# Attention core: the order of the score products, and the sinks held as a column of the scores

## The diff under test

The scores of unit u+2 are issued on TensorE behind the turning of unit u and ahead of the values of unit u-1, and they wait for a new signal, scores_read, that says the banks have been read. On VectorE a unit begins with the reciprocal for unit u, then comes the scaling and the statistics of unit u+2 ("least"), then the output of unit u-1 ("weigh"). The scores are kept with the sign turned: the mask holds +1e30, the smallest value is sought, and the exponential has scale -1 and that smallest value as its bias. The sink, negated once before the units, stands as column 256 of each row of the four score buffers, so the one reduction and the four exponentials have 257 columns and deal with it. Gone from each unit are three small operations on the statistics (L1377 to L1379), the exponential of the sink (L1417) and the addition (L1397). There are four score buffers in place of two, and scores and exponentials lie at other addresses.

```diff
@@ -1261,28 +1261,29 @@
 def attention_core(m, qk, v, gate, turned):
 
 
-
     nc = m.nc
     NQ = QW // P
+    W = 2 * P + 1
     with ExitStack() as c:
         sem = lambda n: m.sem(c, n)
         mask = m.at(93, "att_mask", [P, 2 * P])
         sinks = m.at(94, "att_sinks", [P, QH])
-        s = m.at(95, "att_s", [P, 2, 4, 2 * P])
-        p = m.at(103, "att_p", [P, 2, 4, 2 * P])
         pt = m.at(111, "att_pt", [P, 2, 4, 2 * P])
-        stat = m.at(119, "att_stat", [P, 2, 8, 4])
+        stat = m.at(119, "att_stat", [P, 2, 2, 4])
         rden = m.at(119.5, "att_rden", [P, 4, 4])
         o = m.at(120, "att_ov", [P, 2, 4 * AD])
+        s = m.at(H_AT, "att_s", [P, 4, 4, W + 3])
+        p = m.at(H_AT + 17, "att_p", [P, 2, 4, W + 3])
         sink_loaded, mask_made, turn_done, turn_read = (sem("att_sink_loaded"), sem("att_mask_made"),
                                                         sem("att_turn_done"), sem("att_turn_read"))
-        scores_done, stat_ready, exp_done, pt_done, pt_ready, pv_done, out_ready = (
-            sem("att_scores_done"), sem("att_stat_ready"), sem("att_exp_done"), sem("att_pt_done"),
+        scores_done, scores_read, stat_ready, exp_done, pt_done, pt_ready, pv_done, out_ready = (
+            sem("att_scores_done"), sem("att_scores_read"), sem("att_stat_ready"), sem("att_exp_done"), sem("att_pt_done"),
             sem("att_pt_ready"), sem("att_pv_done"), sem("att_out_ready"))
         units = [(n, jj) for n in range(TT) for jj in range(4)]
         N = len(units)
         NT = (QW + KVW) // P
         lo_of = lambda n: P if n == 0 else 0
+        halves_of = lambda n: (1,) if n == 0 else (0, 1)
         block = c.enter_context(nc.Block())
 
         @block.sync
@@ -1294,13 +1295,55 @@
             pool.memset(mask[:, :], 0.0).then_inc(mask_made, 1)
             pool.wait_ge(mask_made, 1)
 
-            pool.affine_select(out=mask[:, 0:P], in_=mask[:, 0:P], compare_op=ALU.is_gt, fill=-1e30, base=0,
+            pool.affine_select(out=mask[:, 0:P], in_=mask[:, 0:P], compare_op=ALU.is_gt, fill=1e30, base=0,
                                pattern=[[1, P]], channel_multiplier=-1)
-            pool.affine_select(out=mask[:, P:], in_=mask[:, P:], compare_op=ALU.is_ge, fill=-1e30, base=0,
+            pool.affine_select(out=mask[:, P:], in_=mask[:, P:], compare_op=ALU.is_ge, fill=1e30, base=0,
                                pattern=[[-1, P]], channel_multiplier=1).then_inc(mask_made, 1)
 
         @block.tensor
         def _(pe):
+            def scores(u):
+                n, jj = units[u]
+                if u >= 2:
+                    pe.wait_ge(scores_read, u - 1)
+                lo = lo_of(n)
+                for x in range(2):
+                    j = 2 * jj + x
+                    for b in range(2):
+                        part = slice(64 * b, 64 * b + 64)
+                        mm = pe.matmul(m.banks[2 * (u % 2) + b][:, x * 256 + lo:(x + 1) * 256],
+                                       turned[part, j, n * P:(n + 1) * P],
+                                       turned[part, NQ + j // 4, (n - 1) * P + lo:(n + 1) * P],
+                                       start=True, stop=True)
+                mm.then_inc(scores_done, 1)
+
+            def turn(u):
+                n, jj = units[u]
+                pe.wait_ge(exp_done, u + 1)
+                if u >= 1:
+                    pe.wait_ge(pt_ready, u)
+                for half in halves_of(n):
+                    for q in range(4):
+                        mm = pe.transpose(m.banks[4 + half][:, q * P:(q + 1) * P],
+                                          p[:, u % 2, q, half * P:(half + 1) * P], m.ident[:, :])
+                mm.then_inc(pt_done, 1)
+
+            def values(u):
+                n, jj = units[u]
+                pe.wait_ge(pt_ready, u + 1)
+                if u >= 2:
+                    pe.wait_ge(out_ready, u - 1)
+                halves = halves_of(n)
+                for q in range(4):
+                    x, b = q // 2, q % 2
+                    kv = 2 * ((2 * jj + x) // 4) + b
+                    for half in halves:
+                        mm = pe.matmul(m.banks[6 + u % 2][:, q * AD:(q + 1) * AD],
+                                       pt[:, u % 2, q, half * P:(half + 1) * P],
+                                       v[:, n - 1 + half, kv * AD:(kv + 1) * AD],
+                                       start=(half == halves[0]), stop=(half == 1))
+                mm.then_inc(pv_done, 1)
+
             for j in range(NT):
                 if j >= 8:
                     pe.wait_ge(turn_read, j - 7)
@@ -1308,124 +1351,92 @@
                     mm = pe.transpose(m.banks[j % 8][:, t * P:(t + 1) * P], qk[:, t, j * P:(j + 1) * P], m.ident[:, :])
                 mm.then_inc(turn_done, 1)
             pe.wait_ge(turn_read, NT)
-            for i in range(N + 2):
-                if i < N:
-                    n, jj = units[i]
-                    if i >= 2:
-                        pe.wait_ge(stat_ready, 2 * (i - 1))
-                    lo = lo_of(n)
-                    for x in range(2):
-                        j = 2 * jj + x
-                        for b in range(2):
-                            part = slice(64 * b, 64 * b + 64)
-                            mm = pe.matmul(m.banks[2 * (i % 2) + b][:, x * 256 + lo:(x + 1) * 256],
-                                           turned[part, j, n * P:(n + 1) * P],
-                                           turned[part, NQ + j // 4, (n - 1) * P + lo:(n + 1) * P],
-                                           start=True, stop=True)
-                    mm.then_inc(scores_done, 1)
-                if 1 <= i <= N:
-                    u = i - 1
-                    n, jj = units[u]
-                    pe.wait_ge(exp_done, u + 1)
-                    if u >= 1:
-                        pe.wait_ge(pt_ready, u)
-                    halves = (1,) if n == 0 else (0, 1)
-                    for half in halves:
-                        for q in range(4):
-                            mm = pe.transpose(m.banks[4 + half][:, q * P:(q + 1) * P],
-                                              p[:, u % 2, q, half * P:(half + 1) * P], m.ident[:, :])
-                    mm.then_inc(pt_done, 1)
-                if i >= 2:
-                    u = i - 2
-                    n, jj = units[u]
-                    pe.wait_ge(pt_ready, u + 1)
-                    if u >= 2:
-                        pe.wait_ge(out_ready, u - 1)
-                    halves = (1,) if n == 0 else (0, 1)
-                    for q in range(4):
-                        x, b = q // 2, q % 2
-                        kv = 2 * ((2 * jj + x) // 4) + b
-                        for half in halves:
-                            mm = pe.matmul(m.banks[6 + u % 2][:, q * AD:(q + 1) * AD],
-                                           pt[:, u % 2, q, half * P:(half + 1) * P],
-                                           v[:, n - 1 + half, kv * AD:(kv + 1) * AD],
-                                           start=(half == halves[0]), stop=(half == 1))
-                    mm.then_inc(pv_done, 1)
+            scores(0)
+            scores(1)
+            for u in range(N):
+                turn(u)
+                if u + 2 < N:
+                    scores(u + 2)
+                if u >= 1:
+                    values(u - 1)
+            values(N - 1)
 
         @block.vector
         def _(dve):
             step = m.steps(dve, m.dve_step)
+
+            def least(u):
+                n, jj = units[u]
+                lo = lo_of(n)
+                dve.wait_ge(scores_done, u + 1)
+                if u >= 4:
+                    dve.wait_ge(exp_done, u - 3)
+                for b in range(2):
+                    bank = m.banks[2 * (u % 2) + b][:, :].rearrange("p (x k) -> p x k", x=2)[:, :, lo:]
+                    here = dve.scalar_tensor_tensor(
+                        s[:, u % 4, b:4:2, lo:2 * P], bank, -AD ** -0.5,
+                        mask[:, lo:].rearrange("p (o k) -> p o k", o=1).broadcast_to([P, 2, 2 * P - lo]),
+                        ALU.mult, ALU.add)
+                here.then_inc(scores_read, 1)
+                dve.wait_ge(scores_read, u + 1)
+                if u >= 2:
+                    dve.wait_ge(exp_done, u - 1)
+                dve.tensor_reduce(stat[:, u % 2, 0, :], s[:, u % 4, :, lo:W], AX.X, ALU.min).then_inc(stat_ready, 1)
+
+            def weigh(u):
+                n, jj = units[u]
+                out = o[:, u % 2, :]
+                per_head = lambda ap: ap.rearrange("p (h o) -> p h o", o=1).broadcast_to([P, 4, AD])
+                dve.wait_ge(pv_done, u + 1)
+                step(dve.tensor_tensor(out.rearrange("p (h d) -> p h d", d=AD),
+                                       m.banks[6 + u % 2][:, 0:4 * AD].rearrange("p (h d) -> p h d", d=AD),
+                                       per_head(rden[:, u % 4, :]), ALU.mult))
+                here = gate[:, n, 4 * jj * AD:4 * (jj + 1) * AD]
```

(98 more changed lines are left out.)

## The computation

```python
def swa_sink_mixer(h, cos, sin, w_in, sinks, w_out):      # 16 query heads, 4 key/value heads, head size 64
    ...
    s = jnp.einsum('bnikgd,bnjkd->bnkgij', qb, kb) * (D ** -0.5)   # blocks of 128 queries against 256 keys
    ...
    s = jnp.where(valid[None, :, None, None], s, -jnp.inf)
    sink = sinks.astype(f32).reshape(Hk, ATT_GQA)[None, None, :, :, None, None]
    m = jnp.maximum(jnp.max(s, axis=-1, keepdims=True), sink)
    p = jnp.exp(s - m)
    denom = jnp.sum(p, axis=-1, keepdims=True) + jnp.exp(sink - m)
    o = jnp.einsum('bnkgij,bnjkd->bnikgd', p / denom, vb)
    o = o.reshape(b, L, ATT_WIDTH) * jax.nn.silu(gate.astype(f32))
    return o.astype(h.dtype) @ w_out
```

## The kernel as it stood

| what | value |
|---|---|
| median of three runs | 2883.7 us (2882.12 to 2884.31) |
| the profiled execution | 2886.03 us, its span 2884.3 us, mean granted TensorE clock 0.945 |
| busy share of the span | PE 83%, PEld 54%, DVE 58%, ACT 24%, POOL 51% |
| first score product (L1321) / last start of one | 683.0 us / 759.8 us |
| last start of a values product, last gate product (L1392) | about 775.5 us / 776.04 us |
| negation of the maxima (L1378) in following units, start | 719.48, 724.40, 731.83 us and 757.95, 763.28 us |
| one exponential with 256 columns (L1415) | 496 ns mean, 48 of them; a unit has four, and then one of 128x4 (L1417), 190 ns |
| small operations of VectorE on the statistics (L1377, L1378, L1379, L1397, L1398) | 150 to 180 ns each |
| output and gate products of VectorE (L1388, L1392) | 423 and 425 ns |
| idle of ScalarE before L1415, of VectorE before L1388 (668 to 780 us) | 37.0 us behind DVE L1379, 23.2 us behind PE L1349 |
| around 727 us: scores, turning of one unit on PE | 2.08 us and 1.97 us |
| the same around 760 us | 1.13 us and 1.06 us |

### Its profile

One profiled execution on the slowest core, in us unless ns is written; L12 is line 12 of the kernel. 1 busy time (PEld: TensorE's weight loads), 2 busy tenths in 40 slices (PEclk: granted clock), 3 DMA queues, 4 the chain that ended last, 5 costly groups with the idle time before them and its releaser, 6 DMA issues. The chain is left out here.

```text
span 2884.3 us, 28126 instructions
## 1 busy us (share of the span) xinstructions
PE 2400.9 (83%) x9112; PEld 1562.0 (54%) x9112; DVE 1664.1 (58%) x3558; ACT 685.2 (24%) x1765; POOL 1471.0 (51%) x960
## 2 busy tenths in 40 slices
PE   8999689998889979779886988888877777777776
PEld 6888567787778838667755443444322322222222
DVE  1266694324532638661127778888778777555555
ACT  2111233214421230122322222222222222111112
POOL 6777445672167711166445656665554444433331
PEclk9999789998899979889988999999999999999999
DMA  3222001221022200012315999999999999999996
GB/s 129 94 95 95 1 1 62 77 98 35 24 80 88 97 12 1 8 51 84 114 51 212 421 421 421 419 419 408 418 421 422 422 421 422 421 422 421 422 422 261
DMA packets 103879, 642.64 MB, mean 223 GB/s; under 512 B 12624, under 2 KB 13008, under 8 KB 38096
## 3 DMA queue, kind: packets, MB, share of 16 engines
q0 software_dynamic: 73728, 536.90, 44.9%
q1 hardware_dynamic: 30032, 104.24, 10.7%
HBM read 639.00 MB, written 2.10 MB: 222 GB/s over the span
## 5 line engine op out<-in xcount | busy, mean ns | idle before, releaser
L2974 PE MATMUL bank<-peer_row,peer_diag 128*128 128x512 f32 x2048 | 964.0, 617 | 283.0 <-ACT peer_diag L2953 282.0
L2896 POOL DMA_INDIRECT peer_row<-in_peer_uv,peer_ids x512 | 581.7, 1136 | 656.9 <-PE bank L2974 613.0
L2974 PEld LDWEIGHTS bank<-peer_row,peer_diag 128*128 128x128 f32 x2048 | 379.6, 194 | 836.8 <-ACT peer_diag L2953 444.7
L2919 DVE CUSTOM_DVE_ANT_0 peer_row<-peer_row,peer_h_tok 128x1024 f32<-128x1024 f32 x512 | 644.1, 1262 | 322.7 <-DMA peer_row<-in_peer_uv,peer_ids 322.4
L206 POOL TENSOR_TENSOR w_parts<-ring,zero 128x1024 fp32r<-128x1024 f32 x152 | 288.1, 1896 | 308.7 <-PE bank L283 128.6
L209 POOL TENSOR_TENSOR w_parts<-ring,w_parts 128x1024 fp32r<-128x1024 f32 x152 | 368.5, 2424 | 27.6 <-POOL w_parts L206 27.6
L2953 ACT ACTIVATE peer_diag<-ident,peer_weight 128x128 f32<-128x128 f32 x512 | 177.4, 394 | 240.2 <-DVE peer_weight L2911 238.8
L2957 ACT ACTIVATE peer_acts<-peer_dots 128x2 f32<-128x2 f32 x256 | 52.1, 204 | 745.6 <-DVE peer_dots L2919 745.6
L259 PE MATMUL bank<-ssm_h_high,w_parts 128*128 128x512 f32 x512 | 157.8, 389 | 0.8 <-DVEq L642 0.8
L259 PEld LDWEIGHTS bank<-ssm_h_high,w_parts 128*128 128x128 f32 x512 | 96.1, 188 | 20.9 <-DVEq L642 1.0
L2671 PE MATMUL bank<-peer_h_high,w_parts 128*128 128x512 f32 x256 | 107.3, 469 | 0.0
(11 more groups left out here) (547 smaller groups left out, 3870.9 us busy)
## 6 DMA issues: line engine op xcount, KB each, us to landing
ring<-in_weights SPq DMA_DIRECT2D x180, 512.0 KB, 3.3
peer_row<-in_peer_uv,peer_ids POOLq DMA_INDIRECT x512, 24.3
resid<-in_x SPq DMA_DIRECT2D x1, 2048.0 KB, 7.5
out<-resid SPq DMA_DIRECT2D x4, 512.0 KB, 7.7
xa_mem<-in_mem SPq DMA_DIRECT2D x1, 1024.0 KB, 4.8
peer_gain<-in_rows SPq DMA_DIRECT2D x2, 512.0 KB, 6.4
peer_keys<-in_peer_keys SPq DMA_DIRECT2D x1, 1024.0 KB, 7.2
ssm_o_gain<-in_rows SPq DMA_DIRECT2D x1, 512.0 KB, 3.3
```

Of the source, the lines that this page charges most:

```text
L2896: pool.indirect_dma_start(self.rows[row][:, :], None, self.m.ins["peer_uv"], bass.IndirectOffsetOnAxis(ap=self.choice.ids[:, t, slot:slot ...
L2919: dot = dve.tensor_tensor_reduce(mine, mine, self.tokens(slot_of(j)[0]), 1.0, 0.0, ALU.mult, ALU.add, self.dots[:, h % 4, r:r + 1])
L2974: mm = pe.matmul(self.m.banks[2 * t + half][:, :], self.diag[:, j % (2 * GROUP), :], self.rows[row][:, D + half * 512:D + (half + 1) * 512 ...
```

## On the chip

Run time went down by 1.0%.

| | before | after |
|---|---|---|
| median time | 2883.9 us (4 runs) | 2853.5 us (2852.75 to 2854.61, 4 runs) |
| ratio, 95% interval | | 0.9896, 0.9884 to 0.9909 |
| profiled execution / its span | 2886.0 / 2884.3 us | 2854.6 / 2852.9 us |
| start of the first turning of queries and keys | 677.26 us | 676.05 us |
| first scores to first turning of the gated output (the stage) | 682.98 to 777.41 = 94.4 us | 681.77 to 753.03 = 71.3 us |

The change took 30.4 us off, 18 us more than was forecast. In the profiled executions 23.1 us come from the stage that was changed (3.6 ahead of the wide rounds, 15.4 in them, 4.1 at the end), 1.2 us from ahead of it and 7.0 us from behind it, where the instructions are the same.

A forecast was written before the change was run, and what follows sets the result against it. A ring of waits, no engine, bounds the units at full clock; some 12 units gaining 0.6 to 0.8 us give about 8, the clock another 4: 2883.7 - 12 = 2871.7, predicted 2872 us, 2862 to 2880 in 8 cases of 10.

The forecast's parts named there:

- the sum: Whole kernel: about 8 us from some 12 units, another 4 from the clock; 2883.7 - 12 = 2871.7 us.
- a ring over two units, of 10.5 us, sets the pace before: Sixteen units: no engine bounds them at full clock; a ring of waits takes 10.5 us, 5.2 per unit.
- the values (1.90 us), the sink's exponential (0.2) and the small operations (0.5) leave it: Ring of two units: the change takes these three terms off it.
- about 8.2 to 8.6 us are left for two units: Ring after the change: 4.1 to 4.3 us per unit, meeting PE's own 4.1.
- I take 4.4: Full-clock unit after the change: 4.4 us taken, 0.8 us gained for each unit.
- nothing but the units and their clock is in the sum: Forecast gain: some 12 units give about 8 us, half of the slow stretch saved gives another 4.
- gain less: First four units: half as wide, said to gain less than the 0.8 us of a unit at full clock.
- what is gained comes through to the end: Behind the core: work waits at a barrier, so the core's gain reaches the end, 2883.7 - 12 = 2871.7 us.
- the stage at the low clock gains little: Around 727 us: units 7.4 us apart, PE busy almost without a gap and bounding; the order gains little.
- fewer gaps give back about 4 us of clock: PE in the units: fewer gaps raise the clock sooner; half of the slow stretch saved gives another 4 us.
- The strongest way to the other side: Most units: denser PE granted the low clock, each 7.4 us, 20 us more, 2904 us; slower given 0.04.

## Looking back

### Why the prediction was wrong

The forecast was 2872 us (2862 to 2880), a gain of 12 us. The measured time is 2853.5 us, a gain of 30.4 us. The direction and the mechanism held; the gain was mis-sized, since the sum had terms for the units alone and took the new unit too long.

The main cause of the gain: the values' product left the ring of waits (the chain of steps, from engine to engine, that one unit hands to the unit after the next) that set the pace of the units, and with it the sink's small operations. At full clock a unit took 5.24 us before and 4.00 us after, and at 4.00 TensorE is full. With the values alone put ahead of the scores again the kernel took 2872.5 us and a unit 4.87 us: 19.0 of the 30.4 us were gone. With the old sink operations alone put back it took 2867.8 us and a unit 4.27 us. The two losses add up to more than the gain, because each also holds several microseconds of clock and of later, unchanged code.

Where the gain lies in the profiled executions, 31.4 us in all: 15.4 us in the eleven rounds from unit 4 on, 3.6 us ahead of them, 4.1 us at the end of the stage, 7.0 us behind it and 1.2 us ahead of it.

- **That a ring over two units, of 10.5 us, sets the pace before: right.** Two full-clock rounds take 10.48 us (740.53 to 751.01 in the lines below), and 10.49 us with idle TensorE time filled by products nobody reads.
- **That the values (1.90 us), the sink's exponential (0.2) and the small operations (0.5) leave it: right, 2.6 us against 2.48 measured (10.48 to 8.00 for two units).** With the new order and the old sink operations two units took 8.54 us, so the order is worth 1.94 us and the sinks then 0.54. From start to start in the two traces the ring lost 1.83 us by the values, 0.46 by the small operations, 0.14 because the two halves of the scaling no longer wait for each other, 0.09 by the sink's exponential and about 0.06 between scores and scaling, and gained about 0.1 where the turning is followed by scores in place of values. The four score buffers and the new signal were not tried alone; these terms make up the difference without them.
- **That "about 8.2 to 8.6 us are left for two units" and "I take 4.4": this is the first step that failed.** Taking the three terms off 10.5 leaves 7.9; I rounded up to 8.2 to 8.6, then up again to 8.8. Measured are 8.00. The gain of a full-clock unit is 1.24 us, not 0.8; over the eleven wide rounds that is 13.6 us. They gained 15.4, since the kernel before also lost about 4 us in them to the low clock and the one after about 2. Against the 12 us of the forecast, clock included, this step missed 3 us.
- **That nothing but the units and their clock is in the sum: the second step that failed, and the larger one.** The other 15.9 us of the profiled gain had no term. The first four units were said to "gain less" and were put at nothing: from the first scores to the first wide turning it took 22.4 us before and 18.8 after. The end of the stage was left out: from the last turning on it took 10.6 us before and 6.5 after, with the same work; before, the clock had fallen and the last values took 6.93 us, after they took 3.68 us.
- **That what is gained comes through to the end: right, but more than that came.** 7.0 us of the profiled gain lie behind the stage, in unchanged code: 2.9 us in its first 490 us, 1.7 us in the next 257 and 2.4 us in the last 1,300. Over eight kernels with the same code there that part took 2099.9 to 2106.9 us; the kernel after has the lowest value and the one before the highest, and the slowest kernel of all (TensorE's new order alone, 2895.0 us) has 2100.3. So this part does not follow the length of the stage. Ahead of the stage, too, unchanged code ended 674.3 to 677.3 us in. The granted clock was 0.89 in some kernels and 0.90 in others over those first 490 us, and 0.95 to 0.97 over the next 257. With 24.1 us of products nobody reads ahead of the new stage the median rose by 30.0 us, but in the profiled execution only 1.7 us of the rise were behind the stage; with 6.0 us ahead, 3.4 us were. The cause of the last 7 us stays open.
- **That the stage at the low clock gains little: not tested.** The kernel after had no run of full rounds at the low clock to set beside the 7.4 us of before.
- **That fewer gaps give back about 4 us of clock: near in size, by luck.** With filler in the gaps, the old kernel's eleven wide rounds ran at full clock throughout and took 57.1 us in place of 61.5, so the clock cost about 4 us there. The kernel after did not get all of it back: its eleven rounds took 46.0 us, and 44.0 would be full clock. About 2 us came back in the rounds, and the 4.1 us at the end of the stage, which nobody had counted. The clock is not the main cause: the old kernel with filler took 2876.3 us.
- **The strongest way to the other side, a denser TensorE held at the low clock: did not happen.** TensorE was busy without a gap from 702 to 740 us, and the granted clock was 0.82 up to 721 us and 1.00 behind.

On the clock: PE in the kernel before, timeline around 724 us, and two turnings two rounds apart:

```profile
717.46 1.07 PE L1335 MATMUL bank<-ident,att_p 128*128 128x128 f32 x8 [1.06 <-ACT att_pt L1426]
...
723.02 1.06 PE L1335 MATMUL bank<-ident,att_p 128*128 128x128 f32 x8 [1.70 <-ACT att_pt L1426]
723.92 2.90 PE L1349 MATMUL bank<-att_v,att_pt 128*128 128x64 f32 x16
726.75 2.08 PE L1321 MATMUL bank<-att_turned 64*128 64x256 f32 x8
...
740.53 1.06 PE L1335 MATMUL bank<-ident,att_p 128*128 128x128 f32 x8 [1.29 <-ACT att_pt L1426]
...
751.01 1.07 PE L1335 MATMUL bank<-ident,att_p 128*128 128x128 f32 x8 [1.29 <-ACT att_pt L1426]
```

After gaps of 1.06 and 1.70 us ahead of the turnings the clock went to its lower level (1.2 GHz): the values take 2.90 us and the scores 2.08 us, where they take 1.90 and 1.13 at 2.4 GHz. From 740 to 760 us gaps of 1.29 and 1.47 us did not lower it, so the gaps alone do not tell when it falls. In the kernel after, the clock stayed at 2.4 GHz from 711 us to the end of the units.

The Trainium skill, "TensorE: Matmul & The Clock Gate", "What's actually happening", has it that activity releases a clock that is throttled by default, and that the moment of the change differs with where the work falls against a counter that runs by itself. This case agrees: in the kernel after TensorE was busy without a gap from 702 us, and its granted clock was 0.82 up to 721 us and 1.00 from there to 740 us; and one stage with the same instructions took 69.2, 71.3 and 76.8 us, begun at three moments. The same page, "A second HAM failure mode: psum-queue depth-cycling", tells of small idle times between groups of products that let the clock go up and down. The stage before agrees with it: its clock went down and up, and with the gaps filled its wide rounds all ran at full clock, 57.1 us in place of 61.5.

### What to carry to other kernels

Where no engine is full, write down the ring of waits with its measured terms, subtract what the change takes off it, and stop at the larger of the remainder and the busiest engine's own time; do not round up what the rows give. Then write a term for every stretch of the stage, its start and its end too: here 7.7 us of the gain lay in those two. Moving one engine's order only helps when the engine behind it moves too: here the new order on TensorE alone cost 12 us, part of it by a lower clock, since VectorE still waited for the values before it scaled the next scores. And a few microseconds of difference between two kernels can lie in stages that neither touched: compare the changed stage in the trace before crediting the whole time to the change.

### What the runs showed of the hardware

- TensorE busy 15.3 of 20 us can have the full clock throughout (740 to 760 us before), and busy 19.0 of 19 us one of 0.82 (702 to 721 us after). The busy share of a stretch did not tell its clock.
- The same instructions of the attention stage took 69.2, 71.3 and 76.8 us as they began at other moments, and one kernel's ten runs spread over 16.6 us (2873.58 to 2890.16), where the four runs of the kernel without the delay lay within 1.9 us.
- Two scalings of 128x512 in all on VectorE, on separate data, took 1.42 us with a wait between them and 1.29 us without.
- An exponential over 257 columns took 499 ns against 496 ns over 256 (means of 48), and the reduction over 1028 elements 1.22 us as over 1024: the sink's column costs next to nothing.
